# A hybrid encoder layer on eight cores: the first norm's gains on the own rows and on the keys' product, and no work for GpSimd in the key loop

### What does this kernel compute?

```python
xn = rmsnorm(h, norm_mix_g)          # (x * rsqrt(mean(x^2) + eps)) * g, g per column
proj = xn @ w_in                     # q, k, v, low-rank gate, swish gates of two head groups
log_a = log_sigmoid(g_lr @ w_gate + b_gate) / TAU
# gated linear attention and retention, both causal by chunks of 64 rows:
contrib = (kc * exp(b_last - bcum))^T vc          # per chunk
s_prev  = carry_states(decay, contrib)            # state ahead of each chunk
y = norm(intra + inter) * silu(gate);  h = h + y @ w_out
```

### What does the change do?

The gains of the first norm leave the ten units of input weights. They go on the own rows and on T. The own rows are loaded a second time into `own_x` once their first products are over (`k_done` 1); ScalarE writes scaled high parts (`scaled_hi`, eight copies of 128 columns, in round 2) and VectorE scaled low ones (`scaled_lo`, in round 3). `t_hi_of` and `t_lo_of` multiply by the gain of the row. The ten units are split like all others, in one instruction on each engine.

All of GpSimd's work in the key loop goes to other engines: VectorE adds `la_sum` (two buffers), writes all low parts of keys and those of block 0. The parts of the sum and `every` are gone; TensorE multiplies `ones` and `la_sum` in one unsplit float32 product.

In attention and ahead of the MLP, unit splits move in VectorE's and ScalarE's lists; U_WO+2's low parts are made in two halves.

```diff
@@ SyncE, key loop
             for n in range(XT_SLOTS + 1, TILES):
                 if n == XT_SLOTS + 1:
                     load_rows(XT_SLOTS)
+                load_xt(n)
+                if n == XT_SLOTS + 1:
+                    sp.wait_ge(k_done, 1)
+                    sp.dma_start(own_x[:, :], xt_in[0, :, :]).then_inc(own_reloaded, 16)
                     load_unit(U_Q)
-                load_xt(n)
                 load_rows(n)
-                if n == XT_SLOTS + 1:
-                    load_unit(U_Q + 1)
-                    load_unit(U_Q + 2)
+                if XT_SLOTS + 1 < n < TILES:
+                    load_unit(U_Q + n - XT_SLOTS - 1)
@@ GpSimd
-            for n in range(2, TILES - 3):
-                la_sum_of(n)
-            for n in range(2, TILES - 4):
-                split_keys_lo(pool, G, n)
...
-            split_xf_lo(pool, G, 0)
...
@@ ScalarE
-                    if u < IN_UNITS:
-                        for i in range(HALF_KT):
-                            c, g = slice(i * HB, (i + 1) * HB), G_MIX + (u % 2) * HALF_KT + i
-                            last = copy(hi_of(u)[:, c], raw_of(u)[:, c], gains[:, g:g + 1])
-                    else:
-                        last = copy(hi_of(u), raw_of(u))
-                    last.then_inc(w_hi_ready, 1)
+                    copy(hi_of(u), raw_of(u)).then_inc(w_hi_ready, 1)
+            def scaled_hi():
+
+                act.wait_ge(own_reloaded, 16)
+                act.wait_ge(k_done, 1)
+                for kt in range(KT):
+                    c = slice(kt * P, (kt + 1) * P)
+                    last = copy(a0_hi[:, c], own_x[:, c], gains[:, G_MIX + kt:G_MIX + kt + 1])
+                last.then_inc(scaled_hi_ready, 1)
+                if n == 2:
+                    scaled_hi()
                 split_to(min(n + 1, U_VG))
-                copy(tt_hi[:, f, :], ps[:, T_BANK[f % 3], :]).then_inc(t_hi_ready, 1)
+                copy(tt_hi[:, f, :], ps[:, T_BANK[f % 3], :], gains[:, G_MIX + f:G_MIX + f + 1]).then_inc(t_hi_ready, 1)
@@ VectorE
+            def scaled_lo():
...
+                    last = V.scalar_tensor_tensor(a0_lo[:, c], own_x[:, c], gains[:, G_MIX + kt:G_MIX + kt + 1],
+                                                  a0_hi[:, c].bitcast(F32), ALU.mult, ALU.subtract)
+                last.then_inc(scaled_lo_ready, 1)
+                if 1 < n < TILES - 1:
+                    if n > 2:
+                        dve.wait_ge(la_sum_ready, n - 2)
+                    V.tensor_tensor(la_sum[:, n % 2, :], la_sum[:, (n - 1) % 2, :], dst, ALU.add).then_inc(la_sum_ready, 1)
-                if n == 5:
-                    split_keys_lo(dve, V, 1)
+                if n >= 4:
+                    split_keys_lo(dve, V, n - 3)
+                if n == 3:
+                    scaled_lo()
                 lo_to(n)
+            split_xf_lo(dve, V, 0)
+            split_keys_lo(dve, V, TILES - 3)
             decayed_keys(TILES - 2)
             glr_t_of(TILES - 1)
+            split_keys_lo(dve, V, TILES - 2)
             split_xf_lo(dve, V, 1)
+            log_gate(TILES - 1)
             lo_to(U_VG)
-            log_gate(TILES - 1)
@@ VectorE, ahead of the MLP
             low_of(a1_lo, a1_hi, OT_BANK[1], 1, o_hi_ready, o_lo_ready)
             lo_to(U_FF + 1)
             add_out(1, 0, WO_BANK[0])
-            lo_to(U_FF + 3)
+            lo_to(U_FF + 2)
             h_lo_of(1, G_FFN, 0)
             add_out(1, 1, WO_BANK[1])
+            lo_to(U_FF + 3)
             h_lo_of(1, G_FFN, 1)
@@ TensorE
-                    T.matmul(dst, every[:, :], sum_hi[:, :], start=False, stop=False)
-                    last = T.matmul(dst, every[:, :], sum_lo[:, :], start=False, stop=True)
+                    last = T.matmul(dst, ones[:, :], la_sum[:, (n - 1) % 2, :], start=False, stop=True)
+                if u == U_Q:
+                    pe.wait_ge(scaled_hi_ready, 1)
+                    pe.wait_ge(scaled_lo_ready, 1)
```

More of the change, by code:

```diff
@@ L63 @@
 U_Q, U_GG, U_GR, U_VG, U_VR = 2, 4, 6, 8, 10
-IN_UNITS = 12
 U_MK = 12
@@ L571, in _ @@
                     load_rows(XT_SLOTS)
+                load_xt(n)
+                if n == XT_SLOTS + 1:
+                    sp.wait_ge(k_done, 1)
+                    sp.dma_start(own_x[:, :], xt_in[0, :, :]).then_inc(own_reloaded, 16)
                     load_unit(U_Q)
-                load_xt(n)
                 load_rows(n)
-                if n == XT_SLOTS + 1:
-                    load_unit(U_Q + 1)
-                    load_unit(U_Q + 2)
-            for u in range(TILES - U_LAG - 1, U_MK + 1):
+                if XT_SLOTS + 1 < n < TILES:
+                    load_unit(U_Q + n - XT_SLOTS - 1)
+            for u in range(U_Q + PRE - XT_SLOTS, U_MK + 1):
                 load_unit(u)
@@ L959, in _ @@
             split_to(U_WO + 4)
-            split_to(U_FF + 2)
+            split_to(U_FF + 1)
             o_hi_of(1)
@@ L1008, in _, with lo_first_half @@
             low = [U_Q]
+            begun = []
+            def lo_first_half():
+                u = low[0]
+                begun.append(u)
+                c = slice(0, UNIT // 2)
+                dve.wait_ge(w_hi_ready, u - U_Q + 1)
+                V.tensor_tensor(lo_of(u)[:, c], raw_of(u)[:, c], hi_of(u)[:, c].bitcast(F32), ALU.subtract)
             def lo_to(end):
@@ L1014, in lo_to @@
                     low[0] += 1
-                    dve.wait_ge(w_hi_ready, u - U_Q + 1)
-                    if u < IN_UNITS:
-                        for i in range(HALF_KT):
-                            c, g = slice(i * HB, (i + 1) * HB), G_MIX + (u % 2) * HALF_KT + i
-                            last = V.scalar_tensor_tensor(lo_of(u)[:, c], raw_of(u)[:, c], gains[:, g:g + 1],
-                                                          hi_of(u)[:, c].bitcast(F32), ALU.mult, ALU.subtract)
-                    else:
-                        last = V.tensor_tensor(lo_of(u), raw_of(u), hi_of(u).bitcast(F32), ALU.subtract)
-                    last.then_inc(w_lo_ready, 1)
+                    if u in begun:
+                        c = slice(UNIT // 2, UNIT)
+                        V.tensor_tensor(lo_of(u)[:, c], raw_of(u)[:, c], hi_of(u)[:, c].bitcast(F32), ALU.subtract)\
+                            .then_inc(w_lo_ready, 1)
+                        continue
+                    dve.wait_ge(w_hi_ready, u - U_Q + 1)
+                    V.tensor_tensor(lo_of(u), raw_of(u), hi_of(u).bitcast(F32), ALU.subtract).then_inc(w_lo_ready, 1)
             def own_lo_of(i):
@@ L1130, in _ @@
             gate_weights()
-            dve.wait_ge(fills, 1)
-            V.tensor_copy(every[:, :], ones[:, :])
             for n in range(TILES):
@@ L1162, in t_lo_of @@
                 dve.wait_ge(t_hi_ready, f + 1)
-                V.tensor_tensor(tt_lo[:, f, :], ps[:, T_BANK[f % 3], :], tt_hi[:, f, :].bitcast(F32), ALU.subtract)\
-                    .then_inc(t_lo_ready, 1)
+                V.scalar_tensor_tensor(tt_lo[:, f, :], ps[:, T_BANK[f % 3], :], gains[:, G_MIX + f:G_MIX + f + 1],
+                                       tt_hi[:, f, :].bitcast(F32), ALU.mult, ALU.subtract).then_inc(t_lo_ready, 1)
             def gla_operands():
@@ L1363, in _ @@
             low_of(a1_lo, a1_hi, 4, 1, q_hi_ready, q_lo_ready)
+            lo_to(U_WO + 2)
             row_max(1)
             low_of(a0_lo, a0_hi, P_BANK[0], 0, p_hi_ready, p_lo_ready)
+            lo_first_half()
             mv_low(1, 0)
@@ L1368, in _ @@
             low_of(a0_lo, a0_hi, P_BANK[1], 1, p_hi_ready, p_lo_ready)
+            lo_to(U_WO + 3)
             low_of(a1_lo, a1_hi, OT_BANK[0], 0, o_hi_ready, o_lo_ready)
```

41 lines of the change are left out of this document (14 added, 27 removed).

### Where does the old version spend its time?

One profiled execution on the slowest core, in us unless ns is written; L12 is line 12 of the kernel. 1 busy time (PEld: TensorE's weight loads), 2 busy tenths in 40 slices (PEclk: granted clock), 3 DMA queues, 4 the chain that ended last, 5 costly groups with the idle time before them and its releaser, 6 DMA issues.

```text
span 371.6 us, 4903 instructions; the slowest of 8 cores (369.0 to 371.6 us)
## 1 busy us (share of the span) xinstructions
PE 336.9 (91%) x1864; PEld 285.9 (77%) x1864; DVE 273.7 (74%) x353; ACT 227.8 (61%) x336; POOL 32.9 (9%) x32
## 2 busy tenths in 40 slices
PE   1699789998799999999999999997799989999993
PEld 1699778885588888897998888875587868888772
DVE  2557689999959974666589475668749999999913
ACT  3576776766279824524868295764369578777602
POOL 0000222555100018000000000000000000000000
PEclk9999999999999999999999999998899999999998
DMA  7999963249330020634999969949989999999001
GB/s 165 307 324 334 311 154 108 103 134 328 105 115 1 0 78 36 225 127 160 302 306 312 311 227 295 302 155 302 317 284 227 319 337 327 340 340 314 2 2 56
DMA packets 13382, 78.89 MB, mean 212 GB/s; under 512 B 1616, under 2 KB 1840, under 8 KB 5296
## 3 DMA queue, kind: packets, MB, share of 16 engines
q1 hardware_dynamic: 13216, 78.57, 65.8%
q10 hardware_dynamic: 144, 0.02, 0.0%
HBM read 78.06 MB, written 0.52 MB: 211 GB/s over the span
## 4 chain that ended last, share of the span: by engine, by line
PE 69%; DVE 17%; ACT 6%; issue 3%; DMA 3%; SPq 0%; DVEq 0%; ACTq 0%
PE ps L1432 21%; PE ps L1433 21%; PE ps L1434 21%; DVE w_raw_lo L1022 7%; DVE w_raw_lo L1019 4%; ACT w_hi L641 3%; DMA w_raw<-wk_in 3%; PE ps L1588 3%; DVE kdr L1109 1%; PE ps L1645 1%; ACT gate L744 1%; PE ps L1649 1%; DVE xt_raw_lo L1041 1%; PE ps L1623 1%; DVE yc L1388 1%
## 5 line engine op out<-in xcount | busy, mean ns | idle before, releaser
L1022 DVE TENSOR_TENSOR w_raw_lo<-w_raw,w_hi 128x2048 fp32r<-128x2048 f32 x52 | 117.0, 2284 | 6.9 <-ACT w_hi L641 6.9
L1432 PE MATMUL ps<-w_hi,a_hi 128*128 128x512 f32 (+1 forms) x232 | 93.8, 404 | 17.1 <-DVE w_raw_lo L1123 10.6
L641 ACT ACTIVATE w_hi<-w_raw 128x2048 fp32r<-128x2048 f32 x52 | 97.0, 1906 | 4.1 <-DMA w_raw<-w_in 4.1
L1433 PE MATMUL ps<-w_raw_lo,a_hi 128*128 128x512 f32 (+1 forms) x232 | 91.8, 396 | 0.0
L1432 PEld LDWEIGHTS ps<-w_hi,a_hi 128*128 128x128 f32 x232 | 45.2, 195 | 28.7 <-issue 14.8
L1434 PE MATMUL ps<-w_hi,own_x_lo 128*128 128x512 f32 (+2 forms) x136 | 53.4, 393 | 0.0
L1433 PEld LDWEIGHTS ps<-w_raw_lo,a_hi 128*128 128x128 f32 x232 | 45.4, 196 | 8.2
L1434 PE MATMUL ps<-w_hi,a_lo 128*128 128x512 f32 x96 | 38.3, 399 | 0.0
L1019 DVE SCALAR_TENSOR_TENSOR w_raw_lo<-w_raw,gains,w_hi 128x512 fp32r<-128x512 f32 x40 | 33.6, 899 | 2.7 <-ACT w_hi L641 2.7
L641 ACT ACTIVATE w_hi<-w_raw,gains 128x512 fp32r<-128x512 f32 (+1 forms) x48 | 31.1, 719 | 6.1 <-DMA w_raw<-wk_in 6.1
L1432 PE MATMUL ps<-w_hi,xt_hi 128*128 128x272 f32 x112 | 33.1, 295 | 1.5 <-issue 1.5
(11 more groups left out here) (227 smaller groups left out, 576.2 us busy)
## 6 DMA issues: line engine op xcount, KB each, us to landing
w_raw<-w_in SPq DMA_DIRECT2D x62, 1024.0 KB, 10.2
xt_raw<-xt_in SPq DMA_DIRECT2D x7, 512.0 KB, 10.4
xr_raw<-xr_in SPq DMA_DIRECT2D x7, 512.0 KB, 12.4
w_raw<-wk_in SPq DMA_DIRECT2D x3, 528.0 KB, 12.9
mem_raw<-mem_in SPq DMA_DIRECT2D x1, 1024.0 KB, 4.9
w_raw<-wk_in SPq DMA_DIRECT2D x2, 264.0 KB, 5.9
own_x<-xt_in SPq DMA_DIRECT2D x2, 256.0 KB, 4.7
h<-x_in SPq DMA_DIRECT2D x1, 512.0 KB, 13.1
```

What stands on the lines that cost most here:

```text
L641: return A.activation(dst, src, ACT.Copy, scale=scale)
L1022: last = V.tensor_tensor(lo_of(u), raw_of(u), hi_of(u).bitcast(F32), ALU.subtract)
L1432: T.matmul(dst, a_hi, b_hi, start=start, stop=False)
L1433: T.matmul(dst, a_hi, b_lo, start=False, stop=False)
```

### What were the times without the change?

| | us |
|---|---|
| median of 3 runs (372.19 to 373.26) | 373.21 |
| the profiled execution, as a run | 373.43 |
| its span, slowest core (core 4) | 371.6 |
| spans of cores 0 to 7 | 369.2, 370.2, 369.0, 371.5, 371.6, 371.2, 369.7, 370.1 |
| mean granted clock of cores 0 to 7 | 0.994, 0.986, 0.993, 0.979, 0.988, 0.981, 0.992, 0.993 |
| busy on core 4: TensorE, VectorE, ScalarE, GpSimd | 336.9, 273.7, 227.8, 32.9 |
| chain that ended last: TensorE, VectorE, ScalarE, issue, DMA | 69%, 17%, 6%, 3%, 3% |

### What happened to the run time?

Faster: a run takes 2.7% less time than it did.

| | before | after |
|---|---|---|
| median, us (4 runs each, side by side) | 373.24 (372.19 to 374.91) | 363.31 (362.23 to 363.57) |
| ratio, 95% interval | | 0.9725 (0.9683 to 0.9766) |
| span, slowest core of the profiled run | 371.6 (core 4) | 361.7 (core 1) |
| own gates, cores 0 to 7, us | 106.0, 105.6, 106.0, 105.8, 105.8, 106.3, 106.5, 107.0 | 101.8, 103.7, 101.9, 102.0, 103.3, 101.4, 101.6, 103.3 |
| first turned hidden block, us behind the own gates | 172.2 on four cores, 173.7 on two, 174.8 on two | 167.2 to 167.3 on all |

The account below looks back on a forecast made before the run. VectorE was taken to bound the loop's tail before 106 us, and to matter again behind 246; TensorE was full between. 371.6 - 3.4 - 8.1 = 360.1; slowest core 361.2 + 1.86 = 363.1, forecast 363 us (361 to 365).

Parts of the forecast that it names:

- The waiting behind GpSimd: Key loop: VectorE instructions are lengthened while GpSimd works; removing that work saves VectorE 7.8 us of waiting.
- rival 2: Key loop: offloading to GpSimd was right, long VectorE instructions have another cause; loop +2.4 us, total 369 us, chance 0.05.
- 3.35 us undisturbed, the row at 53.73: Key loop, VectorE: four-instruction unit split priced at 3.35 us against 2.28 for one; six units save 6.4 us.
- TensorE's price of the unsplit sum: Key loop, TensorE: one fp32 product replacing two for the sum of gates costs +0.2 us, six times 1.2 us.
- ScalarE's scaled copies: Round 2 of the key loop: eight copies of 128 columns add 2.1 us to ScalarE (1.5 to 3.0).
- U_Q's landing: Round 2: U_Q's load lands near 35.5 us, ScalarE reaches it at 37.5, leaving 2 us of cover.
- The rounds: Key loop, TensorE: tile 4 starts at 41.7 us, tile 5 at 55.7, tile 6 at 65.4, tile 7 at 75.1.
- The first term: Key loop up to the own gates: -3.4 us, with bounds of +1.5 and -6.
- Rival 1: Key loop: held by its chain, not VectorE's load, so relieving VectorE brings nothing; 366.5 us, chance 0.14.
- rival 3: Attention: holes pass to another wait, or the weights bind; half of the second term, 366 us, chance 0.10.
- The second term: Attention, reordered unit splits: -5.5 us on an undisturbed core, -8.1 on the profiled one; bounds 0 and -8.1.
- 8.1 us of haste are just covered: MLP: spare time of the weights' loads, 3.3 us plus 2 to 3 more, just allows the 8.1 us earlier start.

Follow-up runs that it names:

- late-load run: The changed kernel with the load of U_Q held until the keys of tile 2 are done: 365.40 us, ratio 0.9791 to the kernel before.
- loop-only run: The changed kernel with VectorE's and ScalarE's attention orders put back as before, leaving the key-loop change: 369.51 us, ratio 0.9896 to the kernel before.

### Why was the prediction right, and where its steps missed?

**The waiting behind GpSimd** (rival 2 against it) is confirmed, and was under-counted. In the trace of before on core 1 VectorE's instructions in the loop were 11.9 us above their shortest forms; in the changed kernel 0.3. I had counted 7.8 us. The missing part sat in the step "3.35 us undisturbed, the row at 53.73": that row was itself disturbed, as the 2.74 us of the run with gains on the weights show. So the 6.4 us for the units' split were really 2.8, and the rest was waiting. The two errors cancel in the sum, 14.2 against 14.7 us, which is luck, and so the sum was near: VectorE's busy time up to the own gates fell by 6.5 us on core 1, where I had -5.4. They do not cancel in the explanation: I gave the factor's move much of the credit, and it has next to none. The additions were well priced: 2.18 us for the scaled low parts (2.1 forecast), 0.69 for each `k_lo`, 0.42 for each `la_sum`.

**TensorE's price of the unsplit sum**, +0.2 us each, failed. The row at 46.50 is such a product, and the next one starts at 46.74: 0.24 us, which is two of the products it replaced (0.12 each, as from 46.38 to 46.50). The 0.59 us of the row I took was from the start of one record to the end of the other, and the product after it overlaps most of the second. Nothing was lost where I had charged 1.2 us.

**ScalarE's scaled copies** took 2.34 us to the next start (2.1 forecast). **U_Q's landing**: forecast 35.5, measured 38.84 on core 1; ScalarE came at 39.24 instead of 37.5. The 2 us of cover were 0.4 there and gone on three cores (2, 6 and 7), where ScalarE waited 0.25, 0.21 and 0.90 us; so "no wait of ScalarE for DMA at U_Q's split" missed. The rate in 20 to 30 us was 285 and not 324 GB/s on core 1. The late-load run then showed what lay behind that cover.

**The rounds**: tile 4 started at 43.44 (41.7 forecast) and tile 5 at 57.14 (55.7) on core 1, 1.5 us of it from its late start in round 2. From there the steps held: ahead of the last exponents, where TensorE had waited 2.49 us, no wait is left. Own gates: 102.4 forecast; 101.94 in the median, 103.67 on core 1. The first term, -3.4 us, measured -4.0 in the median of the cores and -3.5 in time alone. Rival 1 (366.5, the chain of waits) was wrong on the sum, yet right on what is left: from U_Q's split on ScalarE the loop takes 64.4 to 64.5 us on every core and passes on each delay of it in full, as the late-load run shows.

**Attention**: both holes went and no other wait took their place (rival 3). The forecast for the first turned hidden block, 166.8 us behind the own gates, measured 167.25. The second term was -4.9 us on an undisturbed core (-5.5 forecast) and -7.6 on core 4 (-8.1), -5.3 in time. No granted clock fell between 250 us and the last few us on any core of the changed kernel. **The weights**: "8.1 us of haste are just covered" held on core 1, by 0.38 us: the last unit landed at 336.35 and its split began at 336.74. It was 20.0 us on its way, not the 17.1 that I had taken as the most. On cores 2, 3 and 4 ScalarE waited for units behind 320 us, 0.16 to 2.9 us in all, and on core 2 TensorE's last hole grew by 0.2 us, so the weights have begun to bind.

**Handing work to GpSimd.** VectorE was saturated in the loop of before, and the run with the keys on GpSimd measured what handing work over does: the way to the own gates is 1.65 us longer. The Trainium skill, "Perfetto Trace Analysis", section Optimizing Scalar/DVE Operations, holds that handing work to GPSIMD may be worth it, with the shared port as its reservation; here the reservation decided. The Trainium skill, "SBUF — State Buffer", section Who interferes with whom, describes the exclusive lock; the ends of the long rows agree with it.

### What carries over to other kernels?

Before an engine's load is counted, compare each form's longest with its shortest duration: a four-column instruction of 2.2 us is waiting, and work given to GpSimd beside a busy VectorE is paid on both. Take "undisturbed" prices only from stretches in which the other engine is silent; a group's mean, and even its most common value, can be disturbed. Where one hole closes and another of like size opens one step on, add up the queue of the engine behind both instead of moving one more step ahead. When the times of two runs overlap, count from an event that each core passes (here the start of one split) to the end of the stage: a price of 1.65 us stood out on all eight cores, where the medians of the runs did not settle it.

### What did the runs show of the hardware that was not expected?

- The waiting hits whatever VectorE instruction with both sources in SBUF comes next: `kdr` of four columns grew from 0.28 to 2.23 us, halves of 128 columns from 0.29 to 1.79, `la_sum` from 0.41 to 1.50. The long ones in these traces all read SBUF only; none of the instructions with a source in PSUM was stretched in the loop.
- An unsplit fp32 product of 256 columns takes 0.24 us to the next start, the same as two products of a high and a low part at 0.12. The sum need not be split for TensorE's sake there, which saves the two instructions a round that wrote its parts.
- One instruction of 2048 columns took 2.28 us, four of 512 with a factor 2.74: the cut in four and the factor together cost 0.46 us. They were not measured apart.
- A stretch at 1.2 GHz had a price in one place and none in another. In the changed kernel four cores (0, 3, 4, 7) have 3.4 us of it between 40 and 48 us and four have none, and all take the same 64.4 to 64.5 us from U_Q's split to the own gates. In the loop-only run 3.4 us of it behind the first attention hole went with 173.4 us to the turned hidden block, against 172.2 in the kernel before on cores without one: 1.2 us.
